# Ten weight places of 2 MB instead of eight, loop buffers in other memory, and an expert loop of five items, in a hybrid decoder layer with 32 experts

### What does this kernel compute?

```python
def rmsnorm(x, gain):
    return x * lax.rsqrt(jnp.mean(x * x, axis=-1, keepdims=True) + EPS) * gain

def moe(xn, ...):                       # xn: 256 tokens after rmsnorm
    logits = tokens @ w_router + b_router
    top_logits, top_idx = lax.top_k(logits, 4)          # 4 of 32 experts for each token
    top_w = jax.nn.softmax(top_logits, axis=-1)
...
    def expert_block(args):             # the rows of one expert, and its number
        xb, e = args
        gu = xb @ w_gate_up[e] + b_gate_up[e]           # (1024 -> 2048)
        gate = jnp.minimum(gu[:, ::2], 7.0)
        up = jnp.clip(gu[:, 1::2], -7.0, 7.0)
        glu = gate * jax.nn.sigmoid(gate * 1.702)
        return ((up + 1.0) * glu) @ w_down[e] + b_down[e]   # (1024 -> 1024)
...

def reference(x, ...):                  # x: (1, 256, 1024) float32
    h = concatenate([meta, x], axis=1)  # 16 meta tokens ahead
    proj = rmsnorm(h, norm1_gain) @ w_in                # (1024 -> 4608)
    u, q, fpre, v, og, gates = jnp.split(proj, IN_SPLITS, axis=-1)
    y_s5 = s5_mixer(u, ...)             # state-space branch, 512 wide
    y_hg = hgrn2_mixer(q, fpre, v, og, ...)             # linear-attention branch, 512 wide
    gate_s5, gate_hg = jnp.split(jax.nn.sigmoid(gates), 2, axis=-1)
    merged = gate_s5 * (y_s5 @ w_branch_s5) + gate_hg * (y_hg @ w_branch_hgrn)
    h = h + merged @ w_out
    h = h + moe(rmsnorm(h, norm2_gain), ...)
    return rmsnorm(h, final_norm_gain)[:, 16:]
```

### Which lines change?

The number of 2 MB places goes from eight to ten; the two new ones (numbers 8 and 9 of `HOME`) lie in the memory of `w_b5` and `w_bh`. `gates` and `w_mix` become one tensor `mixed`, the buffers of the expert loop move into the first 6144 columns of it and into the constant masks of the mixers (`cst` from `C_MASK`), and the final gain `fgain` is loaded at the end, into a place of the ring that is free by then. The bias of gate and up, which lay on 64 partitions with 2048 columns, lies on 128 partitions with 512 columns, and the one-hot column that picks the expert's row is made for 128 partitions. The TensorE loop takes five items a turn behind two items ahead of it (2 + 6 x 5 = 32), where it took four a turn (8 x 4). The pieces of `w_gate_up` are cut otherwise: each partition's 16 KB of a piece are at a distance of 32 KB in HBM, where they were next to one another. `in_pair` gives False, so `load_pair` isn't used. Seven pieces may now be asked for ahead of `wo_mm` 4 (before: five).

```diff
--- before.py
+++ after.py
@@ -32,14 +32,15 @@
 E = 32
 TOPK = 4
 SLOTS = 64
-EXTRA = 16
+EXTRA = 20
 ITEMS = E + EXTRA
 UP, DOWN = 4, 2
 PIECES = UP + DOWN
 PC = 4096
-PLACES = 8
-ROUND = 4
-HOME = [2, 4, 5, 7, 3, 6, 0, 1]
+PLACES = 10
+HEAD, ROUND = 2, 5
+HOME = [4, 5, 2, 3, 8, 9, 6, 7, 0, 1]
+RING = 8
 EPS = 1e-6
 LIMIT = 7.0
 LEVELS = [64, 32, 16, 8, 4, 2, 1]
...
 
 
-        ring = sb("ring", [P, PLACES, PC])
+        ringf = sb("ring", [P, RING * PC])
         cst = sb("cst", [P, C_ALL])
         x = sb("x", [P, TT, D])
-        gates = sb("gates", [P, 2 * KD, SEQ])
-        w_mix = sb("w_mix", [P, 10240])
+        mixed = sb("mixed", [P, 14336])
...
@@ -118,7 +118,17 @@
             return v.rearrange("p (%s) -> p %s" % (" ".join(names), " ".join(names)),
                                **{k: d for k, d in zip(names, dims)})
 
-        ringf = ring[:, :, :].rearrange("p a b -> p (a b)")
+        gatesf, w_mix = mixed[:, 0:2 * KD * SEQ], mixed[:, 2 * KD * SEQ:14336]
+        gates = gatesf.rearrange("p (a b) -> p a b", a=2 * KD)
+        BEYOND = 6144
+
+        def home(place, n=1):
+
+            if HOME[place] < RING:
+                return ringf[:, HOME[place] * PC:(HOME[place] + n) * PC]
+            lo = BEYOND + (HOME[place] - RING) * PC
+            return mixed[:, lo:lo + n * PC]
+
         ident = cst[:, C_ID:C_ID + P]
         tri = cst[:, C_TRI:C_TRI + P]
         steps = cst[:, C_T:C_T + TOK]
...
 
-        x2 = at(w_mix, 0, TT, D)
-        sumT = at(w_mix, 2048, KD, SEQ)
-        xgT = at(w_mix, 4096, 2, 2, 2, SLOTS)
-        xgS = at(w_mix, 8576, 512)
-        squares = at(w_mix, 2048, D)
-        hT = at(w_mix, 4608, 4, 2, SLOTS)
-        gt = at(w_mix, 5120, 512)
-        sgm = at(w_mix, 5632, 512)
-        up = at(w_mix, 6144, 512)
-        ysl = at(w_mix, 6656, 512)
-        ctr = at(w_mix, 7168, SEQ)
-        pick = at(w_mix, 7424, TT, SLOTS)
-        pickw = at(w_mix, 7552, TT, 2, SLOTS)
-        ohb = w_mix[0:2 * E, 7808:7808 + SLOTS]
-        wrt = at(w_mix, 9472, KD, E)
-        brt = w_mix[:, 9728:9728 + E]
-        lgq = at(w_mix, 9760, TT, P)
+        x2 = at(mixed, 0, TT, D)
+        sumT = at(mixed, 2048, KD, SEQ)
+        squares = at(mixed, 2048, D)
+        gt = at(mixed, 2048, 512)
+        sgm = at(mixed, 2560, 512)
+        up = at(mixed, 3072, 512)
+        hT = at(mixed, 3584, 4, 2, SLOTS)
+        bgu = at(mixed, 4096, 512)
+        xgT = at(mixed, 4608, 2, 2, 2, SLOTS)
+        wrt = at(mixed, 4608, KD, E)
+        lgq = at(mixed, 4864, TT, P)
+        xgS = at(mixed, 5120, 512)
+        brt = mixed[:, 5120:5120 + E]
+        ysl = at(mixed, 5632, 512)
+        ctr = at(cst, C_MASK, SEQ)
+        pick = at(cst, C_MASK + 256, TT, SLOTS)
+        pickw = at(cst, C_MASK + 384, TT, 2, SLOTS)
+        ohb = cst[:, C_MASK + 640:C_MASK + 640 + SLOTS]
+        fgain = ringf[:, HOME[2] * PC:HOME[2] * PC + D]
 
         gain1, gain2, gain_x = pcol[:, 0:8], pcol[:, 8:16], pcol[:, 32:40]
-
-        gatesf = gates[:, :, :].rearrange("p a b -> p (a b)")
-        bgu = gatesf[0:2 * E, 0:2 * D]
...
@@ -264,7 +272,8 @@
 
         x_d = a["x"].rearrange("b (t p) d -> p (b t) d", p=P)
         win_d = a["w_in"].rearrange("l (k p) n -> p (l k) n", p=P)
-        gu_d = a["w_gate_up"].rearrange("l e (i p j) n -> p (l e i) (j n)", i=UP, p=P)
+        gu_d = a["w_gate_up"].rearrange("l e (i p u j) n -> p (l e i) u (j n)", i=UP // 2, p=P, u=2)
+        gu2_d = a["w_gate_up"].rearrange("l e (i p j) n -> p (l e i) (j n)", i=UP // 2, p=P)
         dn_d = a["w_down"].rearrange("l e (i p q) n -> p (l e i) (q n)", i=DOWN, p=P)
 
         GROUPS = [0, 2, 1, 3, 4, 5, 6, 7, 8]
@@ -282,8 +291,28 @@
         def load_piece(q, e, r):
 
             i, place = r % PIECES, r % PLACES
-            src = gu_d[:, bass.ds(e * UP + i, 1), :] if i < UP else dn_d[:, bass.ds(e * DOWN + (i - UP), 1), :]
-            q.dma_start(ring[:, HOME[place]:HOME[place] + 1, :], src).then_inc(landed[place], 16)
+            if i < UP:
+                q.dma_start(home(place).rearrange("p (a n) -> p a n", a=1), gu_d[:, bass.ds(e * (UP // 2) + i // 2, 1), i % 2, :])\
+                    .then_inc(landed[place], 16)
+            else:
+                q.dma_start(home(place).rearrange("p (a n) -> p a n", a=1), dn_d[:, bass.ds(e * DOWN + (i - UP), 1), :])\
+                    .then_inc(landed[place], 16)
+
+        def load_pair(q, e, r):
+
+            i, place = r % PIECES, r % PLACES
+            q.dma_start(home(place, 2).rearrange("p (a n) -> p a n", a=1), gu2_d[:, bass.ds(e * (UP // 2) + i // 2, 1), :])\
+                .then_inc(landed[place], 16)
+
+        def in_pair(r):
+            return False
+
+        def landings(r):
+
+            alone = [n for n in range(r % PLACES, r + 1, PLACES) if not (in_pair(n) and n % 2)]
+            per_round = [n for n in range(PLACES, PLACES + ROUND * PIECES)
+                         if n % PLACES == r % PLACES and not (in_pair(n) and n % 2)]
+            return len(alone), len(per_round)
 
         block = ctx.enter_context(nc.Block())
 
...
@@ -313,43 +342,51 @@
             sp.dma_start(w_out, a["w_out"].rearrange("l (k p) n -> p (l k) n", p=P)).then_inc(s["out_w"], 16)
 
             sp.wait_ge(s["o_mm"], 1)
-            for r in range(3):
+            for r in (0, 1, 2):
                 load_piece(sp, 0, r)
             sp.wait_ge(s["og_used"], 1)
-            load_piece(sp, 0, 3)
+            load_piece(sp, 1, 7)
             sp.wait_ge(s["inv_mm"], 1)
             sp.wait_ge(s["br_mm"], 8)
-            load_piece(sp, 0, 4)
+            for r in (3, 4):
+                load_piece(sp, 0, r)
             sp.wait_ge(s["br_mm"], 16)
             sp.dma_start(wrt, a["w_router"].rearrange("l (k p) n -> p (l k) n", p=P)).then_inc(s["router_w"], 16)
             sp.dma_start(brt, a["b_router"].to_broadcast([P, E])).then_inc(s["router_b"], 16)
-
-            sp.wait_ge(s["mrg_ready"], 4)
-            for g in range(2):
-                sp.dma_start(bgu[E * g:E * (g + 1), :], a["b_gate_up"].rearrange("l e n -> (l e) n")).then_inc(s["expert_rows"], 16)
-            sp.dma_start(fgain, a["final_norm_gain"].rearrange("(o n) -> o n", o=1).to_broadcast([P, D])).then_inc(s["lastgain"], 16)
+            for g in range(4):
+                b, h = g // 2, g % 2
+                sp.dma_start(bgu[E * g:E * (g + 1), :],
+                             a["b_gate_up"].rearrange("l e n -> (l e) n")[:, D * h + 512 * b:D * h + 512 * b + 512])\
+                    .then_inc(s["expert_rows"], 16)
+            load_piece(sp, 0, 5)
             sp.wait_ge(s["ysl_ready"], 1)
             for h in range(2):
                 sp.dma_start(ysl[SLOTS * h:SLOTS * h + E, :],
                              a["b_down"].rearrange("l e n -> (l e) n")[:, 512 * h:512 * h + 512]).then_inc(s["down_bias"], 16)
             sp.wait_ge(s["wo_mm"], 4)
-            for r in range(5, PLACES):
-                load_piece(sp, r // PIECES, r)
+            for r in (6, 8, 9):
+                load_piece(sp, 1, r)
             sp.wait_ge(s["idx_ready"], 1)
-            more_rounds = sp.value_load(idx[0:1, ITEMS + 3:ITEMS + 4], min_val=E // ROUND - 1, max_val=ITEMS // ROUND - 1)
-
-            def load_round(q, last):
+            rounds = sp.value_load(idx[0:1, ITEMS + 2:ITEMS + 3], min_val=(E - HEAD) // ROUND, max_val=(ITEMS - HEAD) // ROUND)
+
+            def load_more(q, lo, hi):
 
                 e = None
-                for r in range(PLACES, ROUND * PIECES + (0 if last else PLACES)):
+                for r in range(lo, hi):
                     if e is None or r % PIECES == 0:
                         e = sp.value_load(idx[0:1, bass.ds(q * ROUND + r // PIECES, 1)], min_val=0, max_val=E - 1)
-                    sp.wait_ge(s["piece_used"], q * (ROUND * PIECES) + (r - PLACES + 1))
-                    load_piece(sp, e, r)
-
-            with sp.Fori(0, more_rounds) as q:
-                load_round(q, False)
-            load_round(more_rounds, True)
+                    if not in_pair(r):
+                        sp.wait_ge(s["piece_used"], q * (ROUND * PIECES) + (r - PLACES + 1))
+                        load_piece(sp, e, r)
+                    elif r % 2 == 0:
+                        sp.wait_ge(s["piece_used"], q * (ROUND * PIECES) + (r - PLACES + 2))
+                        load_pair(sp, e, r)
+
+            with sp.Fori(0, rounds) as q:
+                load_more(q, PLACES, PLACES + ROUND * PIECES)
+            load_more(rounds, PLACES, HEAD * PIECES)
+            sp.wait_ge(s["piece_used"], rounds * (ROUND * PIECES) + (HEAD * PIECES - PLACES + 1))
+            sp.dma_start(fgain, a["final_norm_gain"].rearrange("(o n) -> o n", o=1).to_broadcast([P, D])).then_inc(s["lastgain"], 16)
             for t in range(TT):
                 sp.wait_ge(s["w_last"], t + 1)
                 sp.dma_start(out.rearrange("b (t p) d -> p (b t) d", p=P)[:, t, :], x2[:, t, :]).then_inc(s["out_stored"], 16)
...
@@ -882,10 +919,8 @@
```

(119 more changed lines are left out.)

### What does the profiler show before the change?

The page is one execution under the profiler, slowest core; times in us unless marked ns, Lnnn a source line. Parts: engine busy times, 40 slices in busy tenths (PEclk is TensorE's granted clock), DMA queues, the critical chain, the costliest instruction groups (busy, mean ns, idle before and its releaser), DMA issues.

```text
span 1207.0 us, 14299 instructions
## 1 busy us (share of the span) xinstructions
PE 1163.8 (96%) x5532; PEld 501.3 (42%) x5532; DVE 442.1 (37%) x1108; ACT 181.5 (15%) x330; POOL 3.6 (0%) x11
## 2 busy tenths in 40 slices
PE   8999999999999999999999999999999999999996
PEld 7757798763333333333333333333333333333332
DVE  6889883242322222222333222222222222222224
ACT  4435632020000000000000000000000000000002
POOL 1000000000000000000000000000000000000000
PEclk9999998998999999999999999999999999999999
DMA  6444304836999999999999999999999999999994
GB/s 214 175 173 179 137 1 189 342 153 282 426 430 426 429 430 427 428 431 427 428 429 428 428 428 429 427 430 428 428 430 428 427 430 428 428 430 428 428 429 179
DMA packets 47528, 435.91 MB, mean 361 GB/s; under 512 B 10044, under 2 KB 10240, under 8 KB 22864
## 3 DMA queue, kind: packets, MB, share of 16 engines
q1 hardware_dynamic: 46912, 434.93, 86.2%
q10 hardware_dynamic: 400, 0.58, 0.1%
q0 software_dynamic: 192, 0.08, 0.0%
HBM read 434.53 MB, written 1.05 MB: 361 GB/s over the span
## 4 chain that ended last, share of the span: by engine, by line
PE 68%; DMA 26%; DVE 3%; ACT 1%; issue 1%; ACTq 0%; SPq 0%; DVEq 0%
PE ps L586 65%; DMA ring<-in_w_gate_up 25%; PE ps L589 4%; DVE ring L989 1%; ACT ring L382 1%; DMA ring<-in_s_lambda_im 0%; ACT L382 0%; DVE ring L992 0%; DVE ring L1162 0%; DVE ring L995 0%; DVE w_mix L995 0%; DVE rout L992 0%; DVE rout L995 0%; ACT small L382 0%; DVE x L989 0%
## 5 line engine op out<-in xcount | busy, mean ns | idle before, releaser
L586 PE MATMUL ps<-ring,w_mix 128*64 128x512 f32 (+1 forms) x3168 | 710.2, 591 | 23.1 <-DMA ring<-in_w_gate_up 21.8
L586 PEld LDWEIGHTS ps<-ring,w_mix 128*64 128x64 f32 (+1 forms) x3168 | 227.6, 139 | 458.4 <-issue 399.8
L992 DVE TENSOR_SCALAR w_mix<-ps 128x256 f32<-128x256 f32 x128 | 45.3, 416 | 613.2 <-PE ps L586 613.2
L586 PE MATMUL ps<-ring 128*128 128x256 f32 (+7 forms) x920 | 195.7, 397 | 2.7 <-DVE ring L989 2.2
L586 PEld LDWEIGHTS ps<-ring 128*128 128x128 f32 (+2 forms) x920 | 144.0, 187 | 51.1 <-issue 30.0
L586 PE MATMUL ps<-w_mix 64*128 64x512 f32 (+3 forms) x624 | 142.5, 569 | 0.7 <-issue 0.7
L382 ACT ACTIVATE w_mix<-ps 128x512 f32<-128x512 f32 (+1 forms) x104 | 55.0, 529 | 396.3 <-PE ps L589 212.4
L382 ACT ACTIVATE w_mix<-w_mix 128x512 f32<-128x512 f32 x32 | 20.1, 630 | 514.7 <-DVE w_mix L992 514.7
L989 DVE TENSOR_TENSOR x<-ps,x 128x512 f32<-128x512 f32 x136 | 84.3, 679 | 18.1 <-PE ps L586 18.1
L586 PEld LDWEIGHTS ps<-w_mix 64*128 64x128 f32 (+3 forms) x624 | 51.7, 161 | 88.2 <-issue 86.3
L989 DVE TENSOR_TENSOR ring<-ring 128x256 f32<-128x256 f32 (+5 forms) x182 | 76.4, 472 | 6.6 <-PE ps L586 3.7
(11 more groups left out here) (145 smaller groups left out, 241.7 us busy)
## 6 DMA issues: line engine op xcount, KB each, us to landing
ring<-in_w_gate_up SPq DMA_DIRECT2D x128, 2048.0 KB, 31.2
ring<-in_w_down SPq DMA_DIRECT2D x64, 2048.0 KB, 35.2
ring<-in_w_in SPq DMA_DIRECT2D x9, 2048.0 KB, 7.9
ring<-in_w_out SPq DMA_DIRECT2D x1, 4096.0 KB, 12.9
w_mix<-in_w_branch_s SPq DMA_DIRECT2D x1, 2048.0 KB, 13.6
w_mix<-in_w_branch_hgrn SPq DMA_DIRECT2D x1, 2048.0 KB, 12.6
x<-in_x SPq DMA_DIRECT2D x2, 512.0 KB, 4.4
w_mix<-in_s_w_glu SPq DMA_DIRECT2D x1, 1024.0 KB, 10.1
```

The costliest lines, as they stand in the source:

```text
L586: return nc.tensor.matmul(o, l, r, start=start, stop=stop, skip_group_check=True)
L992: return V.tensor_scalar(o, i, s1, s2, op0, op1) if op1 is not None else V.tensor_scalar(o, i, s1, None, op0)
```

### What were the times without the change?

| | before |
|---|---|
| time, median of 3 runs | 1208.69 us |
| lowest, highest | 1208.61, 1208.96 us |
| the profiled execution's own time | 1208.81 us |
| its span in the profile | 1207.0 us |
| granted TensorE clock, mean over the span | 0.993 of full speed |
| PE (TensorE matmul) busy | 1163.8 us, 96% |
| DVE (VectorE) busy | 442.1 us, 37% |
| ACT (ScalarE) busy | 181.5 us, 15% |
| read from HBM | 434.53 MB, 361 GB/s over the span |
| chain that ended last | PE 68%, DMA 26%, DVE 3% |

### What happened to the run time?

The kernel now needs 0.87% less time.

| | before | after |
|---|---|---|
| time, median | 1208.65 us | 1198.53 us |
| lowest, highest of 4 runs | 1208.34, 1208.96 us | 1197.82, 1199.20 us |
| ratio to before, 95% interval | | 0.9913 (0.9898 to 0.9929) |
| the profiled execution's own time | 1208.81 us | 1199.20 us |
| its span | 1207.0 us | 1197.4 us |

The change took off 10.1 us; the interval stands for 8.6 to 12.3 us. The two profiled executions differ by 9.6 us. The answers to the rows of before follow, with the same columns.

The account below looks back on a forecast made before the run. From about 286 us to the end of the weights, the weight stream was taken to bound the kernel. The sum was 1208.7 - 9.8 + 0.4 = 1199.3 us, with a range of 1196.8 to 1202.8 us.

Parts of the forecast that it names:

- The main cause: Before the saturated weight stream: two more pieces land, leaving 182 to move instead of 184, 2 x 4.90 = 9.8 us less.
- The stream has the same pace and starts no sooner: Saturated stretch from about 286 us: the change doesn't make the 428 GB/s stream faster, and the idle stretch around 280 us stays.
- The room was there: Ahead of wo_mm 4: DMA engines stand still from 240 to 260 us; two places come free after the branches' matmuls.
- The stream remains the bound: Expert loop: TensorE's waits of 21.8 us for gate/up pieces shrink to about 12 and aren't used up.
- The small term: Ahead of the loop: extra one-hot copies on VectorE add 0.4 us.
- The strongest way to the other side: Gate/up pieces strided by 32 KB stream 2% slower, adding 12.5 us, about 1212 us; slower by over 0.2% had chance 0.07.

### Why was the prediction right?

The change gave the kernel two more 2 MB places for expert weights and moved much else to make room. The forecast was 1199.3 us (1196.8 to 1202.8) from 1208.7 us; the kernel takes 1198.53 us, 10.1 us less.

**The main cause is that two more pieces of weights are in SBUF before the saturated part of the weight stream begins.** It was forecast as 2 x 4.90 = 9.8 us, from 2,097,152 bytes at the 428 GB/s of that part. With all else of the change kept but only eight pieces asked for ahead of TensorE, the kernel took 1208.37 us, a ratio of 0.9999 to before (0.9987 to 1.001). With nine ahead it took 1204.16 us. So no piece more gives 0.3 us, which is inside the interval, one gives 4.55 us and two give 10.1 us, where 0, 4.9 and 9.8 us were forecast. On TensorE it shows as items that need not wait: of the 32 items, the first 14 ran at TensorE's own pace before the change and the first 20 after it, and what the others take beyond that pace fell from 28.4 to 18.3 us.

**The stream has the same pace and starts no sooner.** The forecast said that the saturated part would go on at 428 GB/s from about 286 us, with 182 pieces instead of 184. The rate is 428 GB/s in both traces, the DMA engines are empty from 280 to 285 us in both, and the last wait for a gate/up piece ends 9.69 us sooner.

**The room was there.** The forecast found the DMA engines idle from 240 to 260 us, with the memory of the two branch weights free by then. After the change 343 GB/s flow from 240 to 245 us. With all buffers moved and only eight pieces ahead, the time was that of before, so the moves cost nothing that shows.

**The stream remains the bound.** The forecast was that the waits of 21.8 us would shrink to about 12 us and not be used up; they shrank to 13.8 us. They fell by 8.0 us where the time fell by 10.1 us, because the trace counts a wait of TensorE from the end of a matmul which the next one would have overlapped: a wait shown as 1.24 us delays the next group of matmuls by 1.60 us. So the forecast took the rows of waits for the whole loss, and they were three quarters of it; with the stream as the bound this did no harm to the sum. With part of one `w_down` piece left out in each of six turns of the loop, two pieces in all, the changed kernel took 1189.30 us, 9.2 us less again, so it was still the stream that set the end. With 5.8 pieces left out it took 1182.39 us and waited for none: TensorE's own work, 27.76 us an item against 29.37 us at the stream's pace, sets the end there.

**The small term was too small.** For the extra copies of the one-hot column on VectorE ahead of the loop the forecast set 0.4 us. The forecast had no row for it. In the chain it takes 13.79 us before (259.47 to 273.26) and 14.51 us after (260.99 to 275.50) from the end of the last transposes of the router's input to the first matmul behind the routing tables, 0.72 us more; the four other kernels with the change show 14.50 or 14.51 us. The copies account for it. There are four more, at two places of the chain, and each adds 0.18 to 0.20 us. At the first place the kernel after has (start us, us, what):

```profile
271.48 0.17 DVE rout L1413
...
271.67 0.17 DVE rout L1413
...
271.87 0.18 DVE rout L1413
```

and the kernel before only

```profile
269.95 0.17 DVE rout L1375
```

As a part of the whole time the 0.72 us are inside its uncertainty.

**The strongest way to the other side did not come.** It was that gate/up pieces cut at a distance of 32 KB in HBM would stream 2% slower, 12.5 us. The saturated part moves 428 GB/s with either cut. The Trainium skill ("DMA: Bandwidth & Descriptors", "Latency and other measured facts") has copies between HBM tensors at row pitches of large powers of two, with 207 GB/s at 512 KiB and 103 GB/s at 4 MiB. The loads of this case, at 32 KB, show no loss.

### What carries over to other kernels?

When a loop is bound by its weight stream, look for DMA engines that stand idle ahead of it and for memory that is free by then: in this kernel each piece that landed in that gap took its whole transfer time off the end, 4.6 us for one and 10.1 us for two where 4.90 us apiece were forecast. That goes on until the compute engine's own pace sets the end. Find out how far that is from the pace of one item with and without waits, not from the sum of the waits, which showed only three quarters of the loss here. When a change that adds buffers moves many other things as well, hold back the extra requests alone, and the run tells in one number what all the rest is worth.

### What did the runs show of the hardware that was not expected?

TensorE's granted clock differs from execution to execution in two short stretches, and that moves the chain by up to some 2 us, more than the small term of the forecast. The windows of three kernels from 280 to 285 us, in which all work on the first item of the loop, show it. The changed kernel with only eight pieces asked for ahead of TensorE:

```profile
280.00:285.00 5.00, 5.00 (x16) 1.43 (x14) 0.00 (x0) 0.00 (x0) 0.00 (x0) 0.52 0.00 0
```

The same with nine pieces ahead:

```profile
280.00:285.00 5.00, 5.00 (x24) 1.56 (x22) 0.00 (x0) 0.00 (x0) 0.00 (x0) 0.92 0.00 0
```

The changed kernel with two pieces less to load:

```profile
280.00:285.00 5.00, 5.00 (x26) 1.69 (x24) 0.00 (x0) 0.00 (x0) 0.00 (x0) 1.00 0.29 52
```

At 0.52 the stretch lies almost wholly at the lower of the clock's two levels (1.2 and 2.4 GHz); the first 88 matmuls of the item then take 21.82 us in the chain, and 19.76 and 19.74 us in the other two. The changed kernel with six pieces less also shows 0.52, and 21.74 us. Ahead of it TensorE had worked with gaps in either case: it was busy for 8.36 of 10 us from 265 to 275 us and for 4.01 of 5 us after that in the kernel with eight pieces ahead, and for 7.93 and 4.64 us in the one whose clock then was 1.00. What decides between them stays open.

In the changed kernel (0.91 from 280 to 285 us) the loop began 2.40 us later than in the kernel before (its first matmul at 278.75 against 276.35 us), and the first 88 matmuls took 19.77 instead of 21.75 us, so that the two differences nearly cancel. Of the later start, 1.5 us were there at the first transposes already (25.83 against 24.32 us), where the granted clock from 10 to 20 us was 0.83 against 1.00; in the kernel with two pieces less, with the same first part and a clock of 1.00 there, they began at 24.61 us. Two profiled executions alone therefore can't tell differences under some 2 us.
